# A two-layer attention and MoE trunk on eight cores: attention normalization in two stages, the reciprocal by Ln and Exp

## The chip, the cores and the metric

The kernel runs on all eight cores of one Trainium2 chip. Each core takes one sequence of the batch, 2048 tokens of width 1024, and computes the whole network for it; no data pass between cores. The time is that of the slowest core, in device microseconds. A profile shows the engines PE (TensorE; PEld is its weight load), DVE (VectorE), ACT (ScalarE), POOL (GpSimd) and SP (SyncE).

## The reference

Two layers of a token mixer and a feed-forward block. The change lies in the attention of the mixer, which both layers run:

```python
def causal_block_attention(q, k, v):        # 8 heads, 96 wide keys, 64 wide values
    ...
        sc = jnp.einsum('bqhd,bkhd->bhqk', q_blk, k).astype(jnp.float32) * scale
        ...
        sc = jnp.where(mask[None, None], sc, -1e30)
        p = jax.nn.softmax(sc, axis=-1).astype(v.dtype)
        return jnp.einsum('bhqk,bkhd->bqhd', p, v)
...
x = x + token_mixer(rmsnorm(x), ...)        # conv branch, attention, gated merge, projection
x = x + swiglu(rmsnorm(x))                  # layer 0; layer 1: top-2-of-8 experts
```

The queries are projected from a normalized latent, and 32 of the 96 columns of queries and keys are rotated by position.

## The kernel before

All activations are kept transposed, with features on the partitions and tokens along the free dimension. Each layer goes through stages with a barrier between them: keys, values and latents; attention; the convolution branch; the gated merge; the feed-forward block.

In the attention stage (the part of `mixer` from line 486 to 579) the queries are taken in four blocks `qt` of 512, here called parts one to four. A part runs over the eight heads, and for each head over `nk` = 4, 8, 12 or 16 blocks of 128 keys. One pair of head and key block is an item. For each item `SC` (line 540) makes the scores, keys on the partitions and 512 queries along the free dimension, in one of three PSUM banks, PS0 to PS2; the last four items of a head lie on the diagonal, need fewer queries (512, 384, 256, 128 columns) and add the mask by a second small matmul (line 550). `E` (line 552) takes Exp on ScalarE into one of four buffers `PT` and multiplies it with the values. `V` has a 65th column of ones, so partition 64 of the result, bank PS4 for even heads and PS5 for odd ones, is the softmax denominator. There is no maximum subtraction.

The order is written out by hand: `SC` runs two items ahead of `E` (`LA`, line 531). A small scheduler (`Sched`, line 60) keeps one list for each engine in the order in which the code calls it, and adds semaphore waits from the buffers that each call names as read and written. An engine runs its list in order. Every matmul is issued through line 263, every activation through 268, VectorE's two-operand operations through 272 and copies through 291 (ScalarE) and 293 (VectorE).

`normalize` (line 517) divides a head's output by its denominator: ScalarE copies the 64 rows to `ONUM`, VectorE takes the reciprocal of row 64 (line 521), a matmul with one row of ones spreads it over 64 partitions of PS3 in fp32 (line 523), and VectorE multiplies (line 526). `qproj` (line 502) projects the query of the same head for the next part by six matmuls into PS6 and PS7, and rotates it on VectorE. Both are called two items after the head's last one (lines 562 and 570 to 574).

## Time and profile before

| | |
|---|---|
| the two timed runs shown | 4973.21 and 5417.96 us, median 5195.59 |
| the profiled execution | 4968.82 us |
| its span, from the first to the last instruction of the slowest core | 4967.3 us |
| the spans of the eight cores | 4945.9 to 4967.3 us |
| granted TensorE clock, mean over the span | 0.880 to 0.882 |
| busy share of the span | PE 82%, PEld 33%, DVE 45%, ACT 23%, POOL 6% |

A clock of 1.00 is TensorE's full level, 2.4 GHz, and 0.50 its half level, 1.2 GHz; a value between is a mean over time. The profile shows one execution on its slowest core. Matmuls are pipelined and their ends are modelled, so a busy TensorE isn't TensorE at its peak. "Idle before" is the time in which an engine had nothing to run ahead of an instruction, with the instruction that ended that time.

### The profile page before, as it was taken

The numbers are of one execution on the slowest core, as the hardware profiler recorded it, in microseconds if no ns is written. First come the engines' busy times: TensorE is split into PE (matmuls) and PEld (weight loads), VectorE is DVE, ScalarE is ACT, GpSimd is POOL, SyncE is SP. The second block draws the span as 40 slices with busy tenths as digits, with TensorE's granted clock in tenths as the row PEclk, the third lists the DMA queues.
The fourth block names the chain that finished last, engine by engine and source line by source line (L and its number), as shares of the span: only waits on it lengthen the run. The fifth ranks groups of instructions, "written<-read, shape, count | busy, mean of one in ns | idle before, by whom it ended". The sixth has DMA issues, their size and how long they took to land.

```text
span 4967.3 us, 51490 instructions; the slowest of 8 cores (4945.9 to 4967.3 us)
## 1 busy us (share of the span) xinstructions
PE 4092.4 (82%) x16712; PEld 1659.5 (33%) x16712; DVE 2243.2 (45%) x3201; ACT 1141.9 (23%) x2077; POOL 282.2 (6%) x367
## 2 busy tenths in 40 slices
PE   2577866898999457787688589999999999999997
PEld 0222222343434122222233334343433333333342
DVE  2565333434343456434333234444545454545455
ACT  1534531222101253552222211111110101010112
POOL 0000000001100000000000001101010101011010
PEclk9768777998999677777798589999999999999998
DMA  4000014004322200001401022323232323323232
GB/s 97 2 0 1 1 26 68 1 1 45 41 30 26 24 2 1 1 1 26 68 1 20 1 26 33 38 31 40 28 39 30 39 33 35 36 33 38 31 40 68
DMA packets 285473, 136.56 MB, mean 27 GB/s; under 512 B 251424, under 2 KB 254368, under 8 KB 285216
## 3 DMA queue, kind: packets, MB, share of 16 engines
q0 software_dynamic: 274736, 115.30, 19.8%
q1 hardware_dynamic: 10480, 17.97, 1.1%
q8 instruction: 145, 2.38, 0.2%
q14 instruction: 112, 0.92, 0.1%
HBM read 240.13 MB, written 8.39 MB: 50 GB/s over the span
## 4 chain that ended last, share of the span: by engine, by line
PE 74%; DVE 11%; ACT 5%; issue 4%; DMA 4%; DVEq 0%; POOL 0%; SPq 0%; ACTq 0%; POOLq 0%
PE PS L263 74%; DVE ARENA L521 4%; ACT ARENA L268 3%; DVE XRES L272 2%; DVE ARENA L276 2%; DMA ARENA<-w_mla_out 2%; DVE ARENA L272 2%; ACT ARENA L291 1%; DMA ARENA<-w_in 1%; ACT L268 1%; DMA ARENA<-wq_rot 1%; DMA ARENA<-w_ukv 0%; DMA XRES<-xT 0%; DVE ARENA L282 0%; DVEq L180 0%
## 5 line engine op out<-in xcount | busy, mean ns | idle before, releaser
L263 PE MATMUL PS<-ARENA 128*128 128x512 bf16 (+4 forms) x15616 | 3718.0, 393 | 331.3 <-DMA ARENA<-w_in 87.9
L263 PEld LDWEIGHTS PS<-ARENA 128*128 128x128 bf16 (+3 forms) x15616 | 1506.1, 102 | 2551.9 <-issue 1157.9
L268 ACT ACTIVATE ARENA<-PS 128x512 bf16<-128x512 f32 (+1 forms) x1260 | 682.8, 564 | 2315.4 <-PE PS L263 2289.6
L272 DVE TENSOR_TENSOR ARENA<-ARENA,PS 128x512 f32<-128x512 f32 (+2 forms) x696 | 478.0, 687 | 1519.1 <-PE PS L263 1513.3
L272 DVE TENSOR_TENSOR XRES<-XRES,PS 128x512 f32<-128x512 f32 x1024 | 695.6, 687 | 309.3 <-PE PS L263 309.0
L263 PE MATMUL PS<-ARENA,ONESB 128*128 128x512 bf16 x328 | 156.5, 500 | 264.8 <-ACT ARENA L268 255.2
L272 DVE TENSOR_TENSOR ARENA<-ARENA 128x512 bf16<-128x512 f32 (+2 forms) x504 | 339.6, 674 | 58.7 <-DVE ARENA L272 12.1
L521 DVE RECIPROCAL ARENA<-PS 1x512 f32<-1x512 f32 x64 | 214.6, 3354 | 222.8 <-PE PS L263 222.8
L276 DVE SCALAR_TENSOR_TENSOR ARENA<-XRES,VECS,ARENA 128x512 bf16<-128x512 f32 (+1 forms) x288 | 194.0, 745 | 257.0 <-ACT ARENA L268 257.0
L263 PE MATMUL PS<-ARENA,ONESF 1*64 1x512 f32 x128 | 101.9, 889 | 163.9 <-DVE ARENA L521 163.9
L268 ACT ACTIVATE ARENA<-XRES 128x512 bf16<-128x512 f32 x288 | 166.4, 622 | 242.7 <-PE PS L263 160.2
L137 POOL DMA_DIRECT2D ARENA<-w_gate_e x88 | 77.8, 885 | 1857.7 <-PE PS L263 1556.6
L263 PEld LDWEIGHTS PS<-ARENA,ONESB 128*128 128x128 bf16 x328 | 33.1, 101 | 388.7 <-issue 385.6
L291 ACT COPY ARENA<-PS 64x512 f32<-64x512 f32 (+2 forms) x132 | 76.5, 580 | 356.4 <-PE PS L263 356.3
L291 ACT CAST ARENA<-PS 64x512 bf16<-64x512 f32 (+1 forms) x128 | 70.4, 585 | 298.3 <-PE PS L263 297.6
L272 DVE TENSOR_TENSOR ARENA<-PS,ARENA 32x512 f32<-32x512 f32 x144 | 97.3, 687 | 70.3 <-PE PS L263 68.9
L268 ACT ACTIVATE ARENA<-ARENA 128x512 f32<-128x512 f32 (+3 forms) x140 | 71.4, 529 | 205.8 <-DVE ARENA L282 95.5
L268 ACT ACT_TABLE_LOAD x41 | 52.6, 1283 | 220.2 <-PE PS L263 114.0
L137 POOL DMA_DIRECT2D ARENA<-w_up_e x88 | 76.9, 874 | 366.5 <-DMA ARENA<-w_gate_e 366.5
L137 POOL DMA_DIRECT2D ARENA<-w_in x6 | 5.3, 878 | 1601.7 <-DVE ARENA L296 1167.2
L276 DVE SCALAR_TENSOR_TENSOR ARENA<-ARENA,VECS 128x512 f32<-128x512 f32 (+1 forms) x104 | 75.9, 749 | 31.9 <-ACT ARENA L268 25.2
L263 PE MATMUL PS<-CF,ARENA 128*8 128x128 f32 x32 | 9.4, 395 | 83.6 <-DVE ARENA L276 83.6
(42 smaller groups left out, 612.3 us busy)
## 6 DMA issues: line engine op xcount, KB each, us to landing
ARENA<-w_gate_e POOLq DMA_DIRECT2D x88, 256.0 KB, 4.3
ARENA<-w_up_e POOLq DMA_DIRECT2D x88, 256.0 KB, 4.7
ARENA<-w_down_e POOLq DMA_DIRECT2D x88, 256.0 KB, 5.1
XRES<-xT SPq DMA_DIRECT2D x4, 2048.0 KB, 21.0
ARENA<-w_in POOLq DMA_DIRECT2D x2, 4096.0 KB, 30.8
outT<-ARENA SPq DMA_DIRECT2D x32, 256.0 KB, 3.5
ARENA<-w_in POOLq DMA_DIRECT2D x2, 3072.0 KB, 24.1
ARENA<-w_gate POOLq DMA_DIRECT2D x22, 256.0 KB, 4.4
```

Of the source, the lines that this page charges most:

```text
L137: e.ops.append([waits, (lambda h, o=out, i=in_: h.dma_start(out=o, in_=i)), (sem, 16)])
L263: sch.op("pe", lambda h: h.matmul(out, lhsT=lhsT, rhs=rhs, start=start, stop=stop, skip_group_check=True), reads=reads, writes=writes)
L268: sch.op("act", lambda h: h.activation(out=out, in_=in_, func=func, bias=bias, scale=scale), reads=reads, writes=writes)
L272: sch.op(eng, lambda h: h.tensor_tensor(out=out, in0=in0, in1=in1, op=op), reads=reads, writes=writes)
L276: sch.op(eng, lambda h: h.scalar_tensor_tensor(out=out, in0=in0, scalar=scalar, in1=in1, op0=op0, op1=op1), reads=reads, writes=writes)
L291: sch.op("act", lambda h: h.copy(out=out, in_=in_), reads=reads, writes=writes)
L521: sch.op("dve", lambda hh, o=RDEN[q][64:65, :], i=PS[ob][64:65, :]: hh.reciprocal(out=o, in_=i), reads=[bPS[ob]], writes=[bRDEN[q]])
```

## The change

`normalize` becomes two functions. `normalize_a` is called directly behind the head's last value matmul: VectorE copies the 64 rows to `ONUM`; ScalarE takes Ln of the denominator row and Exp of the negative, and copies the result to bf16 in row 64 of a new buffer `RD`; VectorE puts the rounding rest (fp32 value less its bf16 copy) in row 0. `qproj` for the next part follows directly. `normalize_b` is called `NDEF` items later (6 in part one, 8 in the others): one bf16 matmul with ones over 65 rows of `RD`, all others zero, spreads the sum of the two over 64 partitions of PS7, and VectorE multiplies as before. `T2s`, a buffer of the rotation, is single now, and `N_WARM` and `bWARM` are not used. PS7 is also the bank of the rotary half of `qproj`.

```diff
--- before.py
+++ after.py
@@ -27,6 +27,7 @@
 ARENA_BYTES = 140800
 GSZ = (4, 4, 3)
 SAME_ENGINE_SYNC = True
+N_WARM = 0
 
 
 class Tok:
@@ -489,14 +490,20 @@
             PT = [al.get([TT], BF16) for _ in range(4)]
             ONUM = [al.get([TT], F32) for _ in range(2)]
             RDEN = [al.get([TT], F32) for _ in range(2)]
+            RD = [al.get([TT], BF16) for _ in range(2)]
             T1s = [al.get([TT], F32) for _ in range(2)]
-            T2s = [al.get([TT], F32) for _ in range(2)]
+            _t2 = al.get([TT], F32)
+            T2s = [_t2, _t2]
             assert al.off <= ARENA_BYTES - 16384, al.off
             ATT = view(ARENA_BYTES - 16384, [4, S], BF16)
             bQT = [[Buf() for _ in range(NH)] for _ in range(2)]
             bPT = [Buf() for _ in range(4)]
             bONUM, bRDEN = [Buf(), Buf()], [Buf(), Buf()]
-            bT1s, bT2s = [Buf(), Buf()], [Buf(), Buf()]
+            bRD = [Buf(), Buf()]
+            for q in range(2):
+                memset("dve", RD[q], 0.0, [bRD[q]])
+            _b2 = Buf()
+            bT1s, bT2s = [Buf(), Buf()], [_b2, _b2]
             bATT = [[Buf() for _ in range(NT)] for _ in range(NH)]
 
             def qproj(qt, h):
@@ -514,22 +521,29 @@
                 tt("dve", T2s[z][R, :], PS[br][R, :], SIN[R, tsl(qt)], ALU.mult, reads=[bPS[br], bROPE[qt]], writes=[bT2s[z]])
                 tt("dve", Q[R, h, :], T1s[z][R, :], T2s[z][R, :], ALU.add, reads=[bT1s[z], bT2s[z]], writes=[bQ[h]])
 
-            def normalize(qt, h):
+            def normalize_a(qt, h):
                 ob = 4 + (h % 2)
                 q = h % 2
-                cp("act", ONUM[q][0:64, :], PS[ob][0:64, :], reads=[bPS[ob]], writes=[bONUM[q]])
-                sch.op("dve", lambda hh, o=RDEN[q][64:65, :], i=PS[ob][64:65, :]: hh.reciprocal(out=o, in_=i),
-                       reads=[bPS[ob]], writes=[bRDEN[q]])
-                mm(PS[3][0:64, :], ONESF[64:65, 0:64], RDEN[q][64:65, :], True, True,
-                   reads=[bRDEN[q], bCONST], writes=[bPS[3]])
+                cp("dve", ONUM[q][0:64, :], PS[ob][0:64, :], reads=[bPS[ob]], writes=[bONUM[q]])
+                act(RDEN[q][64:65, :], PS[ob][64:65, :], AF.Ln, reads=[bPS[ob]], writes=[bRDEN[q]])
+                act(RDEN[q][64:65, :], RDEN[q][64:65, :], AF.Exp, reads=[bRDEN[q]], writes=[bRDEN[q]], scale=-1.0)
+                cp("act", RD[q][64:65, :], RDEN[q][64:65, :], reads=[bRDEN[q]], writes=[bRD[q]])
+                tt("dve", RD[q][0:1, :], RDEN[q][64:65, :], RD[q][64:65, :], ALU.subtract,
+                   reads=[bRDEN[q], bRD[q]], writes=[bRD[q]])
+
+            def normalize_b(qt, h):
+                q = h % 2
+                mm(PS[7][0:64, :], ONESB[0:65, 0:64], RD[q][0:65, :], True, True,
+                   reads=[bRD[q], bCONST], writes=[bPS[7]])
                 r0 = (h % 2) * 64
-                tt("dve", ATT[r0:r0 + 64, h // 2, tsl(qt)], ONUM[q][0:64, :], PS[3][0:64, :], ALU.mult,
-                   reads=[bONUM[q], bPS[3]], writes=[bATT[h][qt]])
+                tt("dve", ATT[r0:r0 + 64, h // 2, tsl(qt)], ONUM[q][0:64, :], PS[7][0:64, :], ALU.mult,
+                   reads=[bONUM[q], bPS[7]], writes=[bATT[h][qt]])
 
             for h in range(NH):
                 qproj(0, h)
             LA = 2
             cnt = [0, 0]
+            bWARM = Buf()
             for qt in range(NT):
                 Q, bQ = QT[qt % 2], bQT[qt % 2]
                 nk = 4 * qt + 4
@@ -559,8 +573,12 @@
                     mm(PS[ob][0:65, c0:TT], V[:, kc, h, :], PT[p][:, c0:TT], kc == 0, kc == nk - 1,
                        reads=[bV[kc], bPT[p]], writes=[bPS[ob]])
                     if kc == nk - 1:
-                        pending.append((i + 2, h))
-
+                        normalize_a(qt, h)
+                        if qt + 1 < NT:
+                            qproj(qt + 1, h)
+                        pending.append((i + NDEF, h))
+
+                NDEF = min(8, 2 * nk - 2)
                 n = len(items)
                 for i in range(n + LA):
                     if i < n:
@@ -569,14 +587,10 @@
                         E(i - LA)
                     while pending and pending[0][0] <= i - LA:
                         _, h = pending.pop(0)
-                        normalize(qt, h)
-                        if qt + 1 < NT:
-                            qproj(qt + 1, h)
+                        normalize_b(qt, h)
                 while pending:
                     _, h = pending.pop(0)
-                    normalize(qt, h)
-                    if qt + 1 < NT:
-                        qproj(qt + 1, h)
+                    normalize_b(qt, h)
 
             sch.barrier()
             al = Alloc()
```

ScalarE's list at the end of a head in part one, before (the two rows with 64x512 are the copy of the output and that of the projected query; the others are the Exps of the items):

```order
L291 COPY ARENA<-PS5 64x512
L291 CAST ARENA<-PS6 64x512
L268 ACTIVATE ARENA<-PS1 128x256
L268 ACTIVATE ARENA<-PS2 128x128
L268 ACTIVATE ARENA<-PS0 128x512
L268 ACTIVATE ARENA<-PS1 128x384
L291 COPY ARENA<-PS4 64x512
L291 CAST ARENA<-PS6 64x512
```

and now:

```order
L269 ACTIVATE ARENA<-PS5 1x512
L269 ACTIVATE ARENA<-ARENA 1x512
L292 CAST ARENA<-ARENA 1x512
L292 CAST ARENA<-PS6 64x512
L269 ACTIVATE ARENA<-PS2 128x512
L269 ACTIVATE ARENA<-PS0 128x384
L269 ACTIVATE ARENA<-PS1 128x256
L269 ACTIVATE ARENA<-PS2 128x128
```

The copy of the output is gone, three operations on one row stand behind the Exp of 128 columns, and the Exps of 512 and 384 columns, which are the next head's, come behind them instead of ahead.

TensorE's list at a head's end in part two, before (ONESF is the fp32 spreading; 65 rows out is a value matmul, CB the mask; PS6 and PS7 are the query projection):

```order
L263 MATMUL PS5<-ARENA 65x256
L263 MATMUL PS1<-ARENA 128x512
L263 MATMUL PS5<-ARENA 65x128
L263 MATMUL PS2<-ARENA 128x512
L263 MATMUL PS4<-ARENA 65x512
L263 MATMUL PS0<-ARENA 128x512
L263 MATMUL PS4<-ARENA 65x512
L263 MATMUL PS3<-ARENA,ONESF 64x512
L263 MATMUL PS6<-ARENA 96x512 x3
L263 MATMUL PS7<-ARENA 96x512 x3
L263 MATMUL PS1<-ARENA 128x512
```

and now:

```order
L264 MATMUL PS4<-ARENA 65x256
L264 MATMUL PS0<-ARENA 128x512
L264 MATMUL PS4<-ARENA 65x128
L264 MATMUL PS6<-ARENA 96x512 x3
L264 MATMUL PS7<-ARENA 96x512 x3
L264 MATMUL PS7<-ARENA,ONESB 64x512
L264 MATMUL PS1<-ARENA 128x512
L264 MATMUL PS5<-ARENA 65x512
```

The projection stands behind the head's last value matmul (65x128), two items earlier than before, and behind it, in the same bank PS7, the spreading matmul of the head before this one.

## Rows read from the trace of the kernel before

**Rows 1.** The chain that ended last: by engine, then by line

```profile
PE 74%; DVE 11%; ACT 5%; issue 4%; DMA 4%; DVEq 0%; POOL 0%; SPq 0%; ACTq 0%; POOLq 0%
PE PS L263 74%; DVE ARENA L521 4%; ACT ARENA L268 3%; DVE XRES L272 2%; DVE ARENA L276 2%; DMA ARENA<-w_mla_out 2%; DVE ARENA L272 2%; ACT ARENA L291 1%; DMA ARENA<-w_in 1%; ACT L268 1%; DMA ARENA<-wq_rot 1%; DMA ARENA<-w_ukv 0%; DMA XRES<-xT 0%; DVE ARENA L282 0%; DVEq L180 0%
```

**Rows 2.** Windows, attention: layer 0's four parts, then all eight; columns from PE to PEclk

```profile
264.00:344.00 80.00, 53.26 (x173) 21.23 (x172) 52.29 (x47) 21.61 (x50) 0.00 (x0) 0.69 0.00 1
344.00:430.00 86.00, 64.15 (x228) 25.29 (x227) 48.95 (x41) 38.26 (x80) 0.00 (x0) 0.80 0.00 1
430.00:541.00 111.00, 89.28 (x294) 32.80 (x293) 49.79 (x42) 56.17 (x113) 0.00 (x0) 0.76 0.00 1
541.00:653.00 112.00, 88.95 (x303) 30.54 (x301) 33.38 (x19) 68.49 (x137) 0.00 (x0) 0.77 0.00 1
...
sum 774.00, PE 589.15 PEld 220.03 DVE 368.54 ACT 368.85 POOL 0.00; mean PE 73.64 PEld 27.50 DVE 46.07 ACT 46.11 POOL 0.00
```

**Rows 3.** Groups by shape on TensorE: busy, mean ns, idle before, what ended it

```profile
L263 PE MATMUL PS<-ARENA,ONESF 1*64 1x512 f32 x128 | 101.9, 889 | 163.9 <-DVE ARENA L521 163.9
```

**Rows 4.** Groups by shape on VectorE

```profile
L521 DVE RECIPROCAL ARENA<-PS 1x512 f32<-1x512 f32 x64 | 214.6, 3354 | 222.8 <-PE PS L263 222.8
...
L272 DVE TENSOR_TENSOR ARENA<-PS,ARENA 32x512 f32<-32x512 f32 x144 | 97.3, 687 | 70.3 <-PE PS L263 68.9
...
L293 DVE COPY ARENA<-PS 128x512 f32<-128x512 f32 x40 | 26.1, 686 | 20.0 <-PE PS L263 19.9
...
L296 DVE MEMSET ARENA<- 128x768 bf16 x4 | 2.8, 698 | 19.2 <-DMA XRES<-xT 17.8 <-issue 1.2
```

**Rows 5.** Windows: first query projections; then around one head's end in part four

```profile
263.00:267.00 4.00, 2.92 (x12) 1.24 (x12) 3.65 (x7) 1.12 (x2) 0.00 (x0) 1.00 0.00 0
...
550.00:553.00 3.00, 0.86 (x3) 0.23 (x3) 3.00 (x1) 2.04 (x5) 0.00 (x0) 1.00 0.00 0
553.00:560.00 7.00, 6.63 (x14) 2.16 (x15) 0.90 (x2) 2.98 (x5) 0.00 (x0) 0.53 0.00 0
560.00:564.00 4.00, 3.93 (x23) 1.58 (x21) 0.00 (x0) 3.51 (x8) 0.00 (x0) 0.97 0.01 2
```

**Rows 6.** Timeline of the next head in part four: start, length, what, idle before

```profile
558.50 0.60 ACT L268 ACTIVATE ARENA<-PS 128x512 bf16<-128x512 f32 x1 [0.26 <-PE PS L263]
559.36 0.60 ACT L268 ACTIVATE ARENA<-PS 128x512 bf16<-128x512 f32 x1 [0.26 <-PE PS L263]
560.21 2.58 ACT L268 ACTIVATE ARENA<-PS 128x512 bf16<-128x512 f32 x5 [0.26 <-PE PS L263]
...
573.73 3.87 ACT L268 ACTIVATE ARENA<-PS 128x512 bf16<-128x512 f32 x8 [0.26 <-PE PS L263]
...
578.16 3.35 DVE L521 RECIPROCAL ARENA<-PS 1x512 f32<-1x512 f32 x1 [7.75 <-PE PS L263]
...
581.66 1.08 PE L263 MATMUL PS<-ARENA,ONESF 1*64 1x512 f32 x1 [2.31 <-DVE ARENA L521]
```

**Rows 7.** Timeline of ScalarE, at three places of layer 0

```profile
126.57 3.72 ACT L291 COPY ARENA<-ARENA 32x512 bf16<-32x512 bf16 x7 [4.38 <-DVE ARENA L272]
...
230.78 1.28 ACT L268 ACT_TABLE_LOAD   x1 [2.44 <-PE PS L263]
...
659.21 0.60 ACT L268 ACTIVATE ARENA<-PS 128x512 f32<-128x512 f32 x1 [0.82 <-PE PS L263]
659.90 0.63 ACT L268 ACTIVATE ARENA<-ARENA 128x512 f32<-128x512 f32 x1
```

**Rows 8.** Groups by shape on ScalarE

```profile
L291 ACT CAST ARENA<-PS 64x512 bf16<-64x512 f32 x96 | 53.2, 580 | 290.0 <-PE PS L263 289.3
L268 ACT ACT_TABLE_LOAD x41 | 52.6, 1283 | 220.2 <-PE PS L263 114.0 <-DVE ARENA L282 74.9 <-DVE ARENA L272 31.3
```

## The prediction

> **What bounds the kernel now.** I first read the chain that ended last: TensorE holds 74% of it, VectorE 11%, and the reader should see that one VectorE line alone, L521, the reciprocal, stands there with 4% [rows 1]. That line runs only in the two attention stretches, so the price of the change is read there. Each layer's attention has four parts, one for each block of 512 queries; in layer 0 they last 80, 86, 111 and 112 us, and the eight parts of both layers 774 us, at a granted TensorE clock near 0.76 [rows 2]. None of these stretches is full on any engine: of 112 us in the last one TensorE is busy 89, ScalarE 68 and VectorE 33. So it is a chain of waits, not a full engine.
>
> The wait is found under the matmul that spreads 1/denominator over 64 partitions. TensorE idles 163.9 us for the reciprocal ahead of it, in 64 heads, 2.56 us each; the matmul itself, fp32 in two instructions, costs another 101.9 us [rows 3]. The reciprocal takes 3354 ns for a row of 512, where other VectorE operations of that width take 687 [rows 4].
>
> The clock is the second thing to see. In one head of the last part TensorE idles for over 2 us while the reciprocal runs, still at a granted 1.00; then come 7 us at 0.53; then it is back near 1.00 [rows 5]. At the half level (1.2 GHz) the Exps start 0.85 us apart, each waiting for TensorE; at the full level (2.4 GHz) five of them fill 2.58 us back to back, 0.516 each [rows 6]. So TensorE limits at half clock and ScalarE at full clock. A clock of 0.76 means that 48% of the time is spent at half.
>
> **The change part by part.** Removed: the 163.9 us wait, the 101.9 us fp32 matmul, 215 us of reciprocals on VectorE and one ScalarE copy a head. Together 265.8 us of TensorE's path, if nothing took their place.
>
> Added on TensorE: one bf16 matmul of 512 columns for each head. At half clock this is half of an item's 0.85 us, 0.43; at full clock half of that, 0.21 (an item being a score and a value matmul). For 64 heads 14 to 27 us.
>
> Added on ScalarE: Ln, Exp and a copy of one row. The row's single partition saves nothing: the cost goes with the 512 elements. Ln starts, and 0.69 us later Exp of 0.63 [rows 7]; seven copies of this length from the arena take 3.72 us, 0.53 each [rows 7]. So the next instruction may start 0.69 + 0.70 + 0.53 = 1.92 us after Ln's start. These three now stand directly behind the last value matmul, and what is queued behind them on ScalarE is the Exp of the next head's first items, for which TensorE waits, as it is in order. Before, two of those Exps stood ahead of the normalization. So a wait of the same kind comes back:
> - Part four (no query projection to cover it): Ln can start where the reciprocal started; the next Exp ends at 1.92 + 0.60 = 2.52 and its value matmul starts near 2.6. TensorE has one score matmul to do meanwhile, so it idles 2.2 to 2.4 us, as long as now. All that part four saves is the fp32 matmul.
> - Parts one and three: the projection's six matmuls come first, 2.56 us at half clock and 1.3 at full; but ScalarE also copies the projected query (580 ns [rows 8], 0.53 apart), so the Exp ends at 3.05. Idle: about 0.1 us at half clock and 1.6 at full.
> - Part two: with eight items a head and a delay of eight, the deferred bf16 matmul stands directly behind the projection of the next head, and writes the same bank, PS7. It must wait until VectorE has read the bank: the ScalarE copy ends at 2.0, then three VectorE operations of 0.69 (the subtraction, and the two rotary products, the second of which reads PS7), 4.1 us. TensorE idles 1.6 us at half clock and 2.9 at full.
>
> Moved to VectorE: a PSUM copy (686 ns) and a subtraction of 0.69 for each head, against 3354 ns less [rows 4]. With the three rotary operations and the product it has some 4.1 us of work a head, which is covered by all parts (the shortest head is about 5 us). If that cover is gone, in part one, the price is the 0.3 us a head that I charge there. The single T2 buffer costs nothing: its writer and reader stand on one queue. Four memsets cost some 2 us, taken from the row of 698 ns for 768 columns [rows 4]. No DMA moves.
>
> Now a head's period by its path, from one Ln to the next, at either clock. At full clock ScalarE sets it: items at 0.516; the four shortened items of the diagonal 1.8 (eight Exps, five of them full, take 3.87 us; the three last so 1.29, plus one full); 0.56 from the last Exp's end to the reciprocal's start, 577.60 to 578.16 [rows 6]; and 1.92 for the chain.
> - Part four: 12 x 0.516 + 1.8 + 0.56 + 1.92 = 10.5. Part three: the same with 8 x 0.516, and 0.53 for the query copy: 8.95. Part two: the third Exp must wait for the score matmul behind the delayed one, near 4.7; then 2 x 0.516 + 1.8 + 0.56: 8.1. Part one: 1.8 + 0.56 + 1.92 + 0.53 plus 0.3 for PS7: 5.1.
> [...]
>
> Eight heads a part, plus the flush behind the last head, which waits for VectorE twice: 3.5 us in the first three parts and 1 in the last. Parts one to four: 44.3, 68.3, 75.1 and 85.0 us at full clock, 50.3, 87.9, 103.5 and 124.2 at half. If 48% of the time stays at half clock, the rates mix to 47.0, 76.5, 86.5 and 100.2, together 310 us a layer, 620 in all. Against 774 that is 154 us less; minus 2 for the memsets, 152. The profiled execution took 4968.8 us (span 4967.3), so **4817 us**. The median shown, 5195.59, lies between two runs, 4973.21 and 5417.96; I reckon against the profiled execution, which agrees with the lower.
>
> What the clock does is the open size. For better: the fp32 matmul of a single row goes, and stretches with only short idle pieces keep 1.00 (the query projections at the start, TensorE busy 2.92 of 4 us [rows 5]). For worse: part four keeps its idle of over 2 us, and part two makes one. I take the present share and let the range hold the ends.
>
> **Table loads** are the price that would reverse the sign. A load of ScalarE's function table takes 1.28 us [rows 7]; if Ln and Exp needed different tables, each head would need two. The trace speaks against it: after the last attention Exp, the Ln at 659.21 and the Exp at 659.90 run with no load between [rows 7], so the attention's table already holds Ln. The Trainium skill, "ScalarE: Activation LUTs", section "What ACT_TABLE_LOAD costs", puts every switch to a different set at about 2.66 us with its drain; as an estimate from that page, 128 switches would be 340 us, and this change a loss near 5160 us. The same page's section "Table sets: the hidden batching unit" names a set that holds both functions, and the rows agree with that.
>
> **The rivals.**
> - Full clock holds: with the short idles TensorE is never set back. Then 2 x 272.7 = 545 us, 227 less with the memsets: 4742. For it: parts one and three idle less than now. Against: the 2.2 us of part four is what precedes each fall now.
> - Half clock holds and the new ScalarE wait takes the place of the old one: 2 x 365.9 = 732, 40 less: 4929, no measurable change. For it: as above, and the idle of 2.9 us in part two. Against: long dense runs of 12 and 16 items follow each wait, and now such a run brings the clock back each time.
> - Tables are switched in each head after all (a placement of loads that differs inside attention): 128 x 1.283 = 164 us on a chain that TensorE waits for. With the present clock 4817 + 164 = 4981, and since each idle grows by 2.57 us the clock would tend to half: up to 4929 + 164 = 5093, slower. It decides from 119 loads on, where 152 us are spent.
> - The change doesn't do what it says: the division's latency is not deferred, only the multiply is. This is in the forecast for part four; if the idle were 2.56 us in every head, the gain would be 265.8 - 20 - 164 - 2 = 80 us: 4889.
>
> **How the numbers follow.** Forecast 0.56 (4780 to 4865 by itself), full clock 0.17, half clock 0.12, an undiminished wait 0.10, tables 0.05. The range reaches from the full-clock end, 4740, to 4900, past the undiminished wait; left out are the half clock and the tables, 0.17. A measurement of this kernel tells about 2%, 99 us, from no change: below 4870 is faster. That is the forecast and full clock, 0.73, and a fifth of the undiminished wait: 0.75. Slower is 0.03, the upper part of the tables; the rest, 0.22, is within 2%.
>
> **What would show it.** No L521 and no fp32 matmul in attention; TensorE waiting there for ScalarE's Exp instead, near 2.3 us a head in part four; in part two for VectorE ahead of the deferred matmul; still 41 table loads [rows 8]; parts near 47, 76, 86 and 100 us. I am wrong if parts three and four keep 111 us each (half clock), if loads appear between heads, or if something outside the two attention stretches moves.

## The result and the profile after

| | before | after |
|---|---|---|
| median of all runs | 5066.82 us (10 runs) | 4854.47 us (11 runs) |
| lowest | 4968.64 | 4824.12 |
| profiled execution | 4968.82 | 4825.36 |
| its span, slowest core | 4967.3 | 4822.7 |
| granted TensorE clock, by core | 0.880 to 0.882 | 0.892 to 0.897 |

The change makes the kernel faster: after to before is 0.973, 95% interval 0.9691 to 0.9768. In some executions of either kernel the cores of one die run at a lower clock and the time is longer; these are left out of the ratio, here and below, and stand in the medians of all runs. Between the two profiled executions the change saves 143.5 us; the forecast was 152, and 4817 us.

The end of the chain that ended last in the kernel after, by engine, then by line:

```profile
PE 74%; DVE 8%; ACT 7%; issue 5%; DMA 4%; DVEq 0%; ACTq 0%; POOL 0%; SPq 0%; POOLq 0%
PE PS L264 74%; ACT ARENA L269 5%; DVE XRES L273 3%; DVE ARENA L273 2%; DVE ARENA L277 2%; ACT ARENA L292 2%; DMA ARENA<-w_mla_out 2%; DMA ARENA<-w_in 1%; ACT L269 1%; DMA ARENA<-wq_rot 1%; DMA XRES<-xT 1%; DMA ARENA<-w_ukv 0%; DVE ARENA L283 0%; DVEq L181 0%; ACTq L181 0%
```

The reciprocal is gone from the chain; VectorE has 8% of it for 11, and ScalarE 7% for 5 [rows 1]. The wait moved from one engine to the other. The windows of layer 0's four parts and the sum of all eight (columns as in [rows 2]):

```profile
266.00:317.00 51.00, 35.26 (x160) 16.92 (x161) 35.41 (x54) 31.26 (x65) 0.00 (x0) 0.80 0.00 1
317.00:396.00 79.00, 54.24 (x219) 24.43 (x216) 32.44 (x49) 49.99 (x98) 0.00 (x0) 0.80 0.00 1
396.00:479.00 83.00, 66.39 (x280) 26.73 (x280) 32.07 (x48) 65.23 (x129) 0.00 (x0) 0.87 0.00 1
479.00:579.00 100.00, 77.49 (x295) 29.32 (x293) 15.91 (x25) 79.40 (x152) 0.00 (x0) 0.82 0.00 1
...
sum 624.00, PE 464.36 PEld 193.38 DVE 231.29 ACT 451.29 POOL 0.00; mean PE 58.05 PEld 24.17 DVE 28.91 ACT 56.41 POOL 0.00
```

The parts now last 51, 79, 83 and 100 us, where they lasted 80, 86, 111 and 112; the sum is 624 for 774. So 150 us are saved inside the two attention stretches, which is the whole result and 6 us over. Part two gained least, 7 us. The groups by shape of the kernel after, on ScalarE, TensorE and VectorE:

```profile
L269 ACT ACT_TABLE_LOAD x41 | 52.6, 1283 | 219.9 <-PE PS L264 114.9 <-DVE ARENA L283 73.7 <-DVE ARENA L273 31.1
...
L269 ACT ACTIVATE ARENA<-ARENA 1x512 f32<-1x512 f32 x64 | 40.0, 625 | 5.9
L292 ACT CAST ARENA<-ARENA 1x512 bf16<-1x512 f32 x64 | 39.2, 613 | 5.8
L269 ACT ACTIVATE ARENA<-PS 1x512 f32<-1x512 f32 x64 | 37.6, 587 | 52.6 <-PE PS L264 52.6
...
L264 PE MATMUL PS<-ARENA,ONESB 65*64 65x512 bf16 x64 | 27.9, 436 | 67.5 <-DVE ARENA L273 67.5
...
L297 DVE MEMSET ARENA<- 128x512 bf16 x4 | 1.9, 485 | 10.8 <-ACT ARENA L292 10.7
```

There are still 41 table loads, as in [rows 8]. Ln, Exp and the copy of a row take 587, 625 and 613 ns. The bf16 matmul has a mean of 436 ns, where each of the fp32 one's two instructions had 889 [rows 3], but 67.5 us of idle stand ahead of its 64 calls, all ended by VectorE. TensorE's waits in layer 0's attention, 266 to 579 us (in all, times, longest):

```profile
PE PS L264 <- ACT ARENA L269: 45.3, 24, 2.7
PE PS L264 <- DVE ARENA L273: 33.7, 17, 3.1
```

So 79 us of waits are left in one layer, for ScalarE and for VectorE. Where they come from is seen in the timeline of one head's end in part four:

```profile
551.54 0.59 ACT L269 ACTIVATE ARENA<-PS 1x512 f32<-1x512 f32 x1 [0.57 <-PE PS L264]
...
552.93 0.61 ACT L292 CAST ARENA<-ARENA 1x512 bf16<-1x512 f32 x1
553.57 3.14 ACT L269 ACTIVATE ARENA<-PS 128x512 bf16<-128x512 f32 x6
...
554.31 5.20 PE L264 MATMUL PS<-ARENA 128*65 128x512 bf16 x15 [2.70 <-ACT ARENA L269]
```

Ln, Exp and the copy stand ahead of the next head's Exps; the first of those starts 2.03 us after Ln, and TensorE has idled 2.70 us when its value matmul starts, more than the 2.31 us of the reciprocal's time [rows 6]. In part three, behind the query projection, it idles 1.89:

```profile
415.17 1.45 PE L264 MATMUL PS<-ARENA 128*65 128x512 bf16 x4 [1.89 <-ACT ARENA L269]
```

At a head's end in part two:

```profile
368.77 0.59 ACT L269 ACTIVATE ARENA<-PS 1x512 f32<-1x512 f32 x1 [0.70 <-PE PS L264]
...
370.88 0.68 DVE L273 TENSOR_TENSOR ARENA<-ARENA 1x512 bf16<-1x512 f32 x1 [1.40 <-ACT ARENA L292]
...
371.59 1.29 DVE L273 TENSOR_TENSOR ARENA<-PS,ARENA 32x512 f32<-32x512 f32 x2
...
373.03 0.38 PE L264 MATMUL PS<-ARENA,ONESB 65*64 65x512 bf16 x1 [3.12 <-DVE ARENA L273]
```

Here the deferred matmul writes PS7, and waits until VectorE has finished its subtraction and the second of its two rotary products, which reads PS7: 4.26 us after Ln, 3.12 us of it idle. The granted clock around the head's end in part four (windows; the clock is the third column from the right):

```profile
551.50:554.30 2.80, 0.11 (x1) 0.02 (x1) 1.33 (x2) 2.55 (x5) 0.00 (x0) 1.00 0.02 6
554.30:561.00 6.70, 6.69 (x22) 2.29 (x22) 0.71 (x2) 5.47 (x11) 0.00 (x0) 0.75 0.00 0
```

As in [rows 5], the clock still reads 1.00 during the idle and falls after it, here to a mean of 0.75 over 6.7 us.

### The profile page after: what moved, and what is told of

The parts are those of the page before. It is cut to its first block, busy times and chain, and to the rows that moved or that the text cites. A ratio compares the mean times of both kernels' runs of the same rounds, so it can differ in the third digit from the quotient of the medians.

```text
span 4822.7 us, 51534 instructions; the slowest of 8 cores (4800.3 to 4822.7 us)
## 1 busy us (share of the span) xinstructions
PE 3975.0 (82%) x16648; PEld 1635.4 (34%) x16648; DVE 2114.2 (44%) x3269; ACT 1226.8 (25%) x2205; POOL 282.2 (6%) x367
## 4 chain that ended last, share of the span: by engine, by line
PE 74%; DVE 8%; ACT 7%; issue 5%; DMA 4%; DVEq 0%; ACTq 0%; POOL 0%; SPq 0%; POOLq 0%
PE PS L264 74%; ACT ARENA L269 5%; DVE XRES L273 3%; DVE ARENA L273 2%; DVE ARENA L277 2%; ACT ARENA L292 2%; DMA ARENA<-w_mla_out 2%; DMA ARENA<-w_in 1%; ACT L269 1%; DMA ARENA<-wq_rot 1%; DMA XRES<-xT 1%; DMA ARENA<-w_ukv 0%; DVE ARENA L283 0%; DVEq L181 0%; ACTq L181 0%
## 5 line engine op out<-in xcount | busy, mean ns | idle before, releaser
L264 PE MATMUL PS<-ARENA 128*128 128x512 bf16 (+4 forms) x15616 | 3675.2, 390 | 402.7 <-ACT ARENA L269 89.9
L269 ACT ACTIVATE ARENA<-PS 128x512 f32<-128x512 f32 (+5 forms) x1324 | 717.1, 565 | 2346.8 <-PE PS L264 2328.1
L264 PE MATMUL PS<-ARENA,ONESB 128*128 128x512 bf16 (+1 forms) x392 | 185.2, 491 | 330.0 <-ACT ARENA L269 253.3
L273 DVE TENSOR_TENSOR ARENA<-ARENA 128x512 bf16<-128x512 f32 (+3 forms) x568 | 383.1, 674 | 147.2 <-ACT ARENA L292 89.5
L264 PEld LDWEIGHTS PS<-ARENA,ONESB 128*128 128x128 bf16 (+1 forms) x392 | 40.1, 102 | 475.3 <-issue 472.2
L294 DVE COPY ARENA<-PS 64x512 f32<-64x512 f32 (+2 forms) x120 | 72.4, 614 | 233.2 <-PE PS L264 232.1
L269 ACT ACTIVATE ARENA<-ARENA 1x512 f32<-1x512 f32 (+4 forms) x204 | 111.3, 559 | 211.4 <-DVE ARENA L273 95.7
L292 ACT COPY ARENA<-PS 128x512 f32<-128x512 f32 (+1 forms) x68 | 39.7, 584 | 351.0 <-PE PS L264 351.0
L292 ACT COPY ARENA<-ARENA 32x512 bf16<-32x512 bf16 (+1 forms) x88 | 35.9, 457 | 178.9 <-DVE ARENA L277 143.9
```

What stands on the lines that cost most here:

```text
L264: sch.op("pe", lambda h: h.matmul(out, lhsT=lhsT, rhs=rhs, start=start, stop=stop, skip_group_check=True), reads=reads, writes=writes)
L269: sch.op("act", lambda h: h.activation(out=out, in_=in_, func=func, bias=bias, scale=scale), reads=reads, writes=writes)
L273: sch.op(eng, lambda h: h.tensor_tensor(out=out, in0=in0, in1=in1, op=op), reads=reads, writes=writes)
L292: sch.op("act", lambda h: h.copy(out=out, in_=in_), reads=reads, writes=writes)
L294: sch.op(eng, lambda h: h.tensor_copy(out=out, in_=in_), reads=reads, writes=writes)
```

## The experiments

The theory after this reading: the gain comes from the deferral, that is from a TensorE that doesn't stand still at each head's end, and Ln with Exp take part of it back, because they put the latency on ScalarE in front of the next head's Exps. The rival: the cheaper arithmetic (no 3.35 us reciprocal, no fp32 matmul) brings the gain, and the deferral adds little. The kernel before took 4965 to 4974 us beside these runs; savings of single kernels are counted from 4971.

| kernel | runs, us | ratio to before, 95% interval |
|---|---|---|
| the change | 4824 to 4826 (four), 4832, 4854 and 4871 | 0.973, 0.9691 to 0.9768 |
| deferral alone | 4743.59, 4745.45 | 0.954, 0.9499 to 0.9581 |
| Ln and Exp alone | 4864.57 to 4870.41 | 0.9787, 0.9763 to 0.981 |
| change, bank PS3 | 4783.53, 4788.59 | |
| change, first half two items later | 4798.16 to 4801.19 | 0.9651, 0.9623 to 0.9679 |
| change, PS3, row operations spread | 4813.43 | |
| deferral alone, output copy later | 4744.73 to 4748.78 | |
| change, dummy matmuls in the idle | 4801.23, 4803.08 | |
| change without the division | 4602.52, 4640.67 | |
| hybrid | 4738.16 | |
| change, row copied twice | 4886.74 to 4898.63 | 0.9845, 0.9812 to 0.9879 |
| hybrid, reciprocal split on VectorE | 4711.62 to 4714.47 | 0.9485, 0.9466 to 0.9503 |

**The deferral alone.** The arithmetic of before (VectorE's reciprocal, the fp32 matmul into PS3), in the two stages of the change:

```diff
-            def normalize(qt, h):
+            def normalize_a(qt, h):
                 ob = 4 + (h % 2)
                 ...
                        reads=[bPS[ob]], writes=[bRDEN[q]])
+
+            def normalize_b(qt, h):
+                q = h % 2
                 mm(PS[3][0:64, :], ONESF[64:65, 0:64], RDEN[q][64:65, :], True, True,
                 ...
-                        pending.append((i + 2, h))
+                        normalize_a(qt, h)
+                        if qt + 1 < NT:
+                            qproj(qt + 1, h)
+                        pending.append((i + NDEF, h))
```

> The order of the change with the arithmetic of before: the reciprocal stays on VectorE and the fp32 spreading matmul in its own bank, but the matmul stands 8 items (6 in part one) behind the head and the query projection directly behind the head. Theory (the gain is that TensorE no longer waits 2.56 us a head for a latency, so deferral pays; Ln and Exp only move the latency to ScalarE, whose queue hands the wait back): no wait for the reciprocal in any part, the ScalarE block a head shrinks from 1.92 to 0.53 us, the fp32 matmul stays; 4780 to 4820 us, as fast as the change or faster. Rival (a 3.35 us reciprocal can't be hidden, and Ln/Exp is what pays): 4900 us or more.

Measured: 4744 us, below even the theory's range and 81 less than the change. The part of the change that looks like the costly half, the 3.35 us reciprocal and the fp32 matmul, could have stayed. TensorE's wait for the reciprocal, 163.9 us before [rows 3], is 11.8 (the group of the fp32 matmul):

```profile
L263 PE MATMUL PS<-ARENA,ONESF 1*64 1x512 f32 x128 | 78.5, 696 | 29.6 <-DVE ARENA L272 17.8 <-DVE ARENA L521 11.8
```

The windows of layer 0's parts two to four:

```profile
325.00:383.00 58.00, 51.66 (x226) 20.38 (x224) 47.86 (x40) 37.64 (x82) 0.00 (x0) 0.91 0.00 1
383.00:455.00 72.00, 66.08 (x289) 24.08 (x288) 48.05 (x40) 53.65 (x113) 0.00 (x0) 0.95 0.00 1
455.00:539.00 84.00, 71.43 (x302) 23.86 (x301) 32.21 (x17) 65.11 (x136) 0.00 (x0) 0.95 0.00 1
```

The clock is 0.91 to 0.95 in parts two to four, where the change has 0.80 to 0.87. A head's end in part four shows why (timeline):

```profile
503.72 0.58 ACT L291 COPY ARENA<-PS 64x512 f32<-64x512 f32 x1 [0.56 <-PE PS L263]
503.75 3.35 DVE L521 RECIPROCAL ARENA<-PS 1x512 f32<-1x512 f32 x1 [2.92 <-PE PS L263]
504.20 5.05 ACT L268 ACTIVATE ARENA<-PS 128x512 bf16<-128x512 f32 x10
...
504.94 3.84 PE L263 MATMUL PS<-ARENA 128*65 128x512 bf16 x15 [1.15 <-ACT ARENA L268]
...
508.71 1.07 PE L263 MATMUL PS<-ARENA,ONESF 1*64 1x512 f32 x2
```

ScalarE has one copy of 0.58 ahead of the next Exps, and these start 0.48 us after its start; the reciprocal runs beside them for 3.35 us, and the fp32 matmul, 5 us after the copy, waits for nothing. TensorE idles 1.15 us for the 2.70 of the change. From head to head the part takes 9.8 us, for 12.3 in the change. Only in part one is the change ahead: 5.65 for 6.08, from one reciprocal's start to the next.

**Ln and Exp alone.** The arithmetic of the change at the place where before had its normalization, two items into the next head, in PS3:

```diff
-                        normalize_a(qt, h)
-                        if qt + 1 < NT:
-                            qproj(qt + 1, h)
-                        pending.append((i + NDEF, h))
+                        pending.append((i + 2, h))
```

> The arithmetic of the change in the order of before: copy, Ln, Exp, the bf16 pair and the spreading matmul all two items behind the head, in PS3. Theory: the chain Ln, Exp, copy, subtraction (1.92 + 0.7 us, begun only behind two Exps) is as long for TensorE as the reciprocal was, so only the fp32 matmul is saved, 76 of 102 us: 4885 to 4920 us. Rival (the shorter reciprocal pays): 4840 us or less.

Measured: 4867 us, 0.9787 of before; between the two. The group of its spreading matmul, both layers:

```profile
L264 PE MATMUL PS<-ARENA,ONESB 65*64 65x512 bf16 x64 | 29.5, 461 | 160.0 <-DVE ARENA L273 160.0
```

At the old place the wait is nearly as long as the old one: 160.0 us in 64 heads, 2.50 us each, where the reciprocal had 163.9, 2.56 each [rows 3]. So Ln and Exp are hardly quicker for TensorE than the reciprocal; of what this kernel gains, 104 us, the shorter matmul explains 72 (101.9 [rows 3] less 29.5) and the wait 4. The clock rose with it, 0.892 for 0.881; that the rest is the clock's isn't shown. The two halves alone save 227 and 104 us, together 144 (between the profiled executions): they don't add, they get in each other's way, in part by the bank, as the next kernel shows.

**The change with bank PS3.** One edit, the bank of the deferred matmul:

```diff
-                mm(PS[7][0:64, :], ONESB[0:65, 0:64], RD[q][0:65, :], True, True,
-                   reads=[bRD[q], bCONST], writes=[bPS[7]])
+                mm(PS[3][0:64, :], ONESB[0:65, 0:64], RD[q][0:65, :], True, True,
+                   reads=[bRD[q], bCONST], writes=[bPS[3]])
```

> The change with its spreading matmul in PS3, which is free, instead of PS7. Theory: in part two TensorE no longer waits for VectorE ahead of that matmul and waits for the next Exp instead, 1.3 us a head less in 16 heads: 20 us below the change, 4800 to 4810 us. Rival (the wait for the Exp ends as late anyway, or the clock takes it back): as the change, 4825 us.

Measured: 4784 and 4789, some 39 us less than the change: twice what was expected. A head's end in part two (timeline), and the window of part two:

```profile
345.71 0.59 ACT L269 ACTIVATE ARENA<-PS 1x512 f32<-1x512 f32 x1 [0.54 <-PE PS L264]
...
346.83 0.40 PE L264 MATMUL PS<-ARENA,ONESB 65*64 65x512 bf16 x1
...
348.53 1.29 DVE L273 TENSOR_TENSOR ARENA<-PS,ARENA 32x512 f32<-32x512 f32 x2
...
348.96 1.08 PE L264 MATMUL PS<-ARENA 128*65 128x512 bf16 x4 [1.40 <-ACT ARENA L269]
```

```profile
315.00:375.00 60.00, 45.11 (x219) 19.65 (x217) 32.14 (x48) 47.65 (x97) 0.00 (x0) 0.96 0.00 1
```

The deferred matmul now runs 1.12 us after Ln, ahead of the rotary product at 348.53 and not behind it, and the idle left is 1.40 us for ScalarE. The part takes 60 us for 79, a head 6.73 for 9.49: of these 2.76 us the idle gives 1.72 (1.40 for 3.12), and the rest goes with the clock, 0.96 for 0.80. Against the deferral alone, whose matmul is in PS3 too, some 42 us are left: so much more the arithmetic with Ln and Exp costs, its shorter matmul included.

**The first half two items later.** Ln may then come behind two Exps of the next head, as the reciprocal did:

```diff
-                        normalize_a(qt, h)
+                        pend_a.append((i + 2, h))
...
+                    while pend_a and pend_a[0][0] <= i - LA:
+                        normalize_a(qt, pend_a.pop(0)[1])
```

> The change with normalize_a two items later, so that the next head's first two Exps stand ahead of Ln on ScalarE; the query projection stays directly behind the head. Theory (the change's new wait comes from the place of Ln, Exp and copy in ScalarE's list): TensorE's wait for the Exp behind a head, 2.7 us in part four, goes; 4785 us if the share of the half clock stays, down to 4705 if the denser TensorE holds the full clock. Rival (ScalarE's total load is the limit): 4825 us, as the change.

Measured: 4798 to 4801, 25 us less than the change; neither number. The wait did not go. A head's end in part four, and the windows of its second to sixth head and of the last two:

```profile
515.60 2.84 PE L264 MATMUL PS<-ARENA 128*65 128x512 bf16 x11 [2.06 <-ACT ARENA L269]
```

```profile
480.90:532.70 51.80, 40.08 (x187) 14.07 (x185) 10.21 (x15) 47.86 (x96) 0.00 (x0) 1.00 0.00 1
532.70:556.10 23.40, 18.61 (x72) 6.58 (x71) 4.08 (x6) 19.62 (x38) 0.00 (x0) 0.85 0.00 1
```

Ln now stands ahead of the third Exp in place of the first. With two items of look-ahead TensorE runs out all the same, and idles 2.06 us for 2.70. In five heads the clock held at 1.00, and a head took 10.35 us; in the last two it was 0.85, and a head took 11.7. Part three lost by the move: TensorE idles 2.5 us a head there for 1.9, and a head takes 10.9 us for 10.1.

**The row operations spread.** In PS3, Ln at the second item of the next head, Exp at the third, copy and subtraction at the fourth:

```diff
-                        normalize_a(qt, h)
+                        pend_a.extend((i + 2 + step, h, step) for step in range(3))
```

> The change with PS3, and Ln, Exp and copy of a head no longer in one piece: Ln two items behind the head, Exp three, copy and subtraction four. The same ScalarE work, each piece between two Exps of the next head. Theory (the wait comes from three serial ScalarE operations in one piece, against a lead of two items): TensorE's long wait behind a head goes, the clock holds for more of the time, heads of parts one to four near 5.1, 6.2, 8.4 and 9.9 us, 4690 to 4740 us. Rival (ScalarE's total load is the limit, wherever it stands): as the version with normalize_a two items later, 4790 to 4800 us.

Measured: 4813 in one run: a miss, and 27 us more than the change with PS3, which has all three together behind the head. Timeline of part four, and the window of its last seven heads (core 0):

```profile
509.06 0.59 PE L264 MATMUL PS<-ARENA 128*65 128x512 bf16 x2 [0.64 <-ACT ARENA L269]
...
510.32 0.59 PE L264 MATMUL PS<-ARENA 128*65 128x512 bf16 x2 [0.68 <-ACT ARENA L269]
...
511.58 1.89 PE L264 MATMUL PS<-ARENA 128*65 128x512 bf16 x4 [0.67 <-ACT ARENA L269]
```

```profile
493.70:572.70 79.00, 62.87 (x257) 21.28 (x256) 14.29 (x21) 69.16 (x133) 0.00 (x0) 0.91 0.00 1
```

The wait is cut in three pieces of 0.64 to 0.68, and their sum, 1.99, is near the one of 2.06 in the version before. The clock was 0.91: it held through four of the seven heads, 10.5 to 10.7 us each, and fell in the others, 11.8 to 13.2. So cutting the idle up did not spare the clock in every head. Part four gained by it all the same, 11.3 us a head for 12.0 with PS3; the loss lies in the shorter heads, 6.2 for 5.4, 8.2 for 6.7 and 10.9 for 10.1 in parts one to three of layer 0.

**Deferral alone, with ScalarE's output copy two items later.**

```diff
-                cp("act", ONUM[q][0:64, :], PS[ob][0:64, :], reads=[bPS[ob]], writes=[bONUM[q]])
...
+                        pend_a.append((i + 2, h))
...
+                        copy_out(pend_a.pop(0)[1])
```

> The deferral alone, and the ScalarE copy of the output two items later, so that ScalarE never waits for a head's last value matmul. Theory: parts three and four lose the 0.56 us in which ScalarE waits there and about half a copy, 1.1 us a head in 32 heads; parts one and two stay at 6.24 us a head, which is VectorE's work (reciprocal 3.35, rotation 2.06, product 0.68): 4705 to 4720 us. Rival (something else paces parts three and four, such as the fp32 matmul): as the deferral alone, 4745 us.

Measured: 4745 to 4749, no different from the deferral alone; the theory fell. A head of part four took 9.4 us, 0.3 less, and one of part three 8.7, 0.4 more.

**Dummy matmuls in the idle of part four.** Eight matmuls of 512 columns into PS3, which nothing reads, ahead of the next head's first value matmul:

```diff
+                    if qt == NT - 1 and kc == 0 and h > 0:
+                        for _ in range(8):
+                            mm(PS[3][:], ONESB[:], CQN[:, 0, 0:TT], True, True,
+                               reads=[bCONST, bCQN[0][0]], writes=[bPS[3]])
```

> The change with eight matmuls into the unused PS3 put into TensorE's list where it waits for the Exp behind a head in part four (14 heads in both layers); their results are not used. Theory (the idle behind a head is what lowers the clock, and part of the time goes to it): the clock holds, a head of part four takes 10.5 instead of 12.1 us: 20 to 25 us below the change, near 4802. Rival (the ScalarE chain alone sets the pace): as the change, or up to 17 us slower where the eight matmuls run at half clock.

Measured: 4801 and 4803, 23 us less, though work was added. Timeline of a head's end in part four, and a window of that part (core 5):

```profile
508.93 1.89 PE L264 MATMUL PS<-ARENA,ONESB 128*128 128x512 bf16 x8
...
511.79 3.84 PE L264 MATMUL PS<-ARENA 128*65 128x512 bf16 x15 [0.98 <-ACT ARENA L269]
```

```profile
470.00:560.00 90.00, 79.78 (x365) 29.22 (x365) 19.00 (x28) 77.32 (x156) 0.00 (x0) 0.98 0.00 1
```

The row chain on ScalarE and the time of the value matmul behind Ln are unchanged; only TensorE doesn't idle 2.70 us, but runs 1.89 and idles 0.98. The clock holds at 0.98 and a head takes 10.6 us for 12.3. So 1.7 us a head of part four, in 14 heads the 23 us of the result, are the price of the clock and not of the wait itself.

**The change without the division.** It leaves out Ln, Exp, the copy, the subtraction, the spreading matmul and the product; the sums go out undivided.

```diff
-                        normalize_a(qt, h)
+                        r0 = (h % 2) * 64
+                        cp("dve", ATT[r0:r0 + 64, h // 2, tsl(qt)], PS[ob][0:64, :], reads=[bPS[ob]],
+                           writes=[bATT[h][qt]])
...
-                        pending.append((i + NDEF, h))
```

> The change without the division: the undivided 64 rows are copied by VectorE into the attention output, and Ln, Exp, copy, subtraction, spreading matmul and product are left out. It gives what the whole normalization still costs. Theory (waits and clock, not work, make the cost): heads near 4.0, 4.6, 6.6 and 8.1 us at full clock, 4580 to 4640 us, so the change still pays some 200 us for it. Rival (the normalization is hidden by now, attention is paced by its matmuls): above 4750 us.

Measured: 4603 and 4641. Against the mean of the two, division still costs the change some 200 us, 3 us a head; it cost before about 350, and it costs the deferral alone 120.

**The row copied twice.** A dose: the change with the copy on ScalarE made a second time.

```diff
                 cp("act", RD[q][64:65, :], RDEN[q][64:65, :], reads=[bRDEN[q]], writes=[bRD[q]])
+                cp("act", RD[q][64:65, :], RDEN[q][64:65, :], reads=[bRDEN[q]], writes=[bRD[q]])
```

> The change with the ScalarE copy of the row made twice in each head. Theory (ScalarE's three row operations stand on the path of each head): 64 heads by 0.53 us, 34 us over 4825, 4859; with more of the time at half clock, up to 4880. Rival (they lie beside other work, and the loss against the deferral alone comes from somewhere else): 4825, within 8.

Measured: 4887 to 4899, 62 to 74 us over the change; more than the theory's upper end, and the rival is out. Timeline of a head's end in part four:

```profile
554.02 0.59 ACT L269 ACTIVATE ARENA<-PS 1x512 f32<-1x512 f32 x1 [0.57 <-PE PS L264]
...
555.41 1.31 ACT L292 CAST ARENA<-ARENA 1x512 bf16<-1x512 f32 x2
556.75 1.57 ACT L269 ACTIVATE ARENA<-PS 128x512 bf16<-128x512 f32 x3
...
557.49 6.18 PE L264 MATMUL PS<-ARENA 128*65 128x512 bf16 x15 [3.40 <-ACT ARENA L269]
```

The second copy adds 0.70 us to the row (both together 1.31, and the next Exp 1.34 after their start) and the idle grows by just that, from 2.70 to 3.40. Per head that is 45 us in 64 heads. The head of part four grew by 1.2, to 13.5: the rest is the clock. So each microsecond of ScalarE's row operations is paid in full, and about half of it again.

**A hybrid.** Part one as in the change with PS3, parts two to four as in the deferral alone:

```diff
+                if qt > 0:
+                    cp("act", ONUM[q][0:64, :], PS[ob][0:64, :], reads=[bPS[ob]], writes=[bONUM[q]])
+                    sch.op("dve", lambda hh, o=RDEN[q][64:65, :], i=PS[ob][64:65, :]: hh.reciprocal(out=o, in_=i),
+                           reads=[bPS[ob]], writes=[bRDEN[q]])
+                    return
```

> Part one as in the kernel with bank PS3 (logarithm and exponential on ScalarE), parts two to four as in the deferral alone (VectorE's reciprocal, the fp32 matmul later). Theory (a short head pays for the 3.35 us reciprocal, a long one hides it): only part one changes against the deferral alone, 16 heads at 5.3 us instead of 6.24, 15 us off 4744: 4729 (4720 to 4736). Rival (in part one too the deferral alone already hides the reciprocal, and its head is set by the projection and VectorE's rotary work): 4744, no difference.

Measured: one run, 4738, 6 us below the deferral alone, where the theory said 15 and the rival none. One run doesn't decide between them, but the traces do: here is the stretch from the end of part one's first head to that of part two's first, in the deferral alone and then in the hybrid (core 0 of both):

```profile
273.20:330.60 57.40, 44.43 (x167) 17.92 (x166) 47.71 (x40) 22.69 (x52) 0.00 (x0) 0.76 0.00 1
271.70:322.20 50.50, 35.52 (x160) 17.08 (x158) 32.15 (x48) 33.10 (x68) 0.00 (x0) 0.83 0.00 1
```

The hybrid is 6.9 us shorter there, and in layer 1, with 50.7 for 57.4, 6.7: together 14, the theory's 15. In parts two to four their heads differ by 0.12 us at most. In the two traced executions the slowest of cores 0 to 3 ended after 4729 us for 4744.

**The hybrid with the reciprocal split on VectorE.** In parts three and four, so that a bf16 matmul can take the fp32 one's place:

```diff
+                    if qt > 1:
+                        cp("dve", RD[q][64:65, :], RDEN[q][64:65, :], reads=[bRDEN[q]], writes=[bRD[q]])
+                        tt("dve", RD[q][0:1, :], RDEN[q][64:65, :], RD[q][64:65, :], ALU.subtract,
+                           reads=[bRDEN[q], bRD[q]], writes=[bRD[q]])
...
-                if qt > 0:
+                if qt == 1:
                     mm(PS[3][0:64, :], ONESF[64:65, 0:64], RDEN[q][64:65, :], True, True,
```

> The hybrid, and in parts three and four the reciprocal is split by VectorE into two bf16 rows (a copy and a subtraction) so that one bf16 matmul takes the place of the fp32 one. Theory (a head at full clock is paced by ScalarE, so once it is deferred the fp32 matmul of 1.07 us costs next to nothing): as the hybrid, within 8 us, 4729. Rival (the matmul's time is on TensorE's path, as the forecast of the change counted it): 32 heads by 0.6 to 0.8 us, 19 to 26 us less than the hybrid, near 4706.

Measured: 4712 to 4714, the fastest of all, 0.9485 of before. The theory fell and the rival came nearer: 25 us below the hybrid's one run, and 17 by the slowest of cores 0 to 3 in the traced executions, 4712 for 4729. Timeline of a head's end in part four:

```profile
474.90 0.42 DVE L294 CAST ARENA<-ARENA 1x512 bf16<-1x512 f32 x1
...
475.42 0.68 DVE L273 TENSOR_TENSOR ARENA<-ARENA 1x512 bf16<-1x512 f32 x1
...
476.46 0.40 PE L264 MATMUL PS<-ARENA,ONESB 65*64 65x512 bf16 x1
```

The copy and the subtraction follow the reciprocal on VectorE while TensorE works on; the matmul waits for nothing and takes 0.40 for 1.07. A head of part four takes 9.1 us for 9.8, one of part three 7.7 for 8.3, in 32 heads 21 us. So the fp32 matmul's time is on the path at full clock too: while it runs, TensorE makes no scores for ScalarE.

## Why the prediction was right or wrong

**The reference level, the step that failed.** "I reckon against the profiled execution, which agrees with the lower" made 4817 us of a saving of 152. Against the profiled execution that holds: 143.5 were saved, and after took 4825.36, inside the range. But the time on record stood beside a median of 5195.59, taken from the two runs of 4973.21 and 5417.96, and read against that it promises 379 us less, 0.927, where the ratio is 0.973. The median was the number off: with 10 runs it is 5066.82, and five of these lie at 4969 to 4974. A saving and its base have to be given together. The mechanism was right; inside the sum two sizes failed, the share of the half clock and the way it was mixed in, as "The clock" below shows.

**What is removed.** The wait for the reciprocal and the fp32 matmul did go, but "together 265.8 us of TensorE's path, if nothing took their place" is not their worth each: with Ln and Exp at the old place the wait stayed (160.0 us), and with the deferral alone the reciprocal stayed and TensorE waited 11.8 us for it.

**The row chain on ScalarE.** Right in kind: "a wait of the same kind comes back". Ln to the next Exp was to take 1.92 and took 2.03, since the next Exp came 0.64 after the start of the row's copy (552.93 to 553.57), not 0.53; the idle in part four was to be 2.2 to 2.4 and was 2.70. In part three it was to be 1.6 at full clock and 0.1 at half; behind all the heads there it was 1.9, as the clock was back at full by each head's end. The second copy showed that this chain is on the path, by its own 0.70.

**Part two.** Right: the bank was to be read 4.1 us after Ln and TensorE to idle 1.6 to 2.9; it was 4.26 and 3.12. In another bank the wait for VectorE is gone, and 1.40 for ScalarE is left. Leaving the bank gave 39 us, of which the idle explains some 28 (1.72 in 16 heads); the rest goes with the clock.

**The parts.** 47.0, 76.5, 86.5 and 100.2 were forecast; 51, 79, 83 and 100 came in layer 0. The ends at full clock held: 10.5 us a head of part four forecast, 10.35 and 10.6 measured in the two kernels in which the clock held there (Ln two items later, dummy matmuls); in the change, heads over which the clock stayed at 1.00 took 8.3 in part two and 9.1 in part three, for 8.1 and 8.95. In part one a head took 5.65, between the 5.1 and 5.85 forecast; of its 4 us over somewhat more than half are start and flush.

**The clock.** "If 48% of the time stays at half clock" was too much. The granted 0.80 to 0.87 of the four windows means 26 to 40%. At those shares my own rates give 298 us a layer (46.5, 75.0, 80.9 and 95.9), not 310; 313 came. So two sizes were off by some 4 to 5% each and hid one another, and that the sum came within 9 us is in that measure luck: the clock was better by 12 us a layer, and the heads were longer than my path by 15, 0.47 each. Of that 0.11 is the chain's. In part four, which has 4 us over, the way I mixed accounts for the rest: I spread the half level over a whole head, its idle included, but the windows show the idle at 1.00 and the half level in the items behind it. As an estimate: a head of 12.0 us at a mean of 0.86 has 28% of its time at half; in items of 0.853 us for 0.516 that costs 1.3 us, and 10.6 and 1.3 make 11.9, where my mixing makes 11.5. What parts one to three have over (4.5, 4 and 2 us) I can place only in part.

**Rows, tables, VectorE.** The 41 loads stayed, so neither Ln nor Exp costs a switch in attention. The Trainium skill, "ScalarE: Activation LUTs", section "Table sets: the hidden batching unit", names a set that holds both functions; the count agrees. The four memsets took 1.9 us; forecast, 2.

**The rivals.** Full clock (4742) did not come with this change; with the deferral alone the clock held in parts two to four and the time was 4744, by other heads than those I summed. Half clock (4929), table loads (4981 and up) and an undiminished wait (4889) did not come; the last is nearest to what Ln and Exp alone gave, 4867.

**What stays open.** Why the clock held in some heads and not in others over the same idle: over one of 1.89 us in 4 of 14 heads (part three of the change), over one of 2.06, and over three of 0.65. I tried no kernel for that alone. Nor is it shown why the shorter heads lost when the row operations were spread. The single buffer T2 and the memsets of the change were not timed alone; the deferral alone does without both.

## What to carry to other kernels

A latency between two matmuls of an engine that runs in order was here best moved off its queue, not shortened: deferred, a 3.35 us reciprocal on VectorE cost less than a 2.03 us chain on ScalarE (4744 against 4786 us, both with the matmul in PS3), because ScalarE feeds the next matmuls and VectorE doesn't. Before an operation is moved to another engine, ask what is queued behind it there and who waits for that; and before a bank is shared, who reads it last. When a change has two halves, time each alone: here one half was worth 227 us, and the two together 144, or 185 with the matmul in a free bank.

## What the runs showed of the hardware

- An idle of TensorE costs more than its length, because the clock falls behind it to the half level: with eight dummy matmuls in an idle of 2.70 us the kernel got 23 us faster, and each head of part four 1.7 us.
- Idles of 0.98, 1.15 and 1.40 us a head left the clock at 0.95 to 0.98 (dummy matmuls, deferral alone, bank PS3); one of 2.70 left it at 0.82, three of about 0.65 within 3 us at 0.91, and one of 1.89 at 0.88 (part three of the change).
- A reciprocal of one row of 512 took 3.35 us on VectorE in every kernel that had it, five times a subtraction of the same row (0.68); Ln, Exp and a cast of that row on ScalarE took 0.59, 0.63 and 0.61.
